# Transposed system masked by VectorE instead of turned on TensorE, and small products moved in TensorE's order

### Which function is being tuned?

```python
def chunked_gated_delta_rule(q, k, v, g, beta):      # chunks of 64; the kernel takes 4 of 128
    ...
    decay = exp(where(incl, gc[..., :, None] - gc[..., None, :], -inf))
    k_beta = k * beta[..., None]
    lower = where(strict, einsum('bnhid,bnhjd->bnhij', k_beta, k) * decay, 0.0)
    sol = triangular_solve(eye + lower, rhs, lower=True, unit_diagonal=True)
    ...
    qk = einsum('bnhid,bnhjd->bnhij', q, k) * decay
```

### Which lines change?

`turn_lower` (four transposes on TensorE) and `lower_turned` (its copy by ScalarE) go. In their place VectorE multiplies the key-key product, which is symmetric and still in its bank, with the transposed decays `du`, in two operations between `split(3, 0)` and `queries`. The factors of the rows that are missing in it are multiplied in by the two masks `pairs_x` and `halves_x`, which were copies. The S5 matrices' transposes move from eighth 12 to 13, behind `output_norm`; the S5 inputs 1, 2 and 3 join other small products at eighths 29, 44 and 57, and `level_x` of 2 and 4 moves one eighth back.

```diff
-    def turn_lower(j):
-        pe.wait_ge(k.lm, count(j, 1, 1))
-        pe.wait_ge(k.kb, count(j, 2, 2))
-        for n in range(NT):
-            mm = pe.transpose(ps[6][:, n * P:(n + 1) * P], k.dl[:, n, :], ident)
-        mm.then_inc(k.ltr, 1)
...
-        until(12)
-        if j: s5_matrices(j)
         until(13)
         if l: output_norm(l)
+        if j: s5_matrices(j)
...
-        until(28)
-        if j: turn_lower(j)
         until(29)
-        if j: keys_queries(j)
-        until(31)
-        if j: s5_inputs(j, 1)
+        if j: keys_queries(j); s5_inputs(j, 1)
         until(36)
         if j: level_x(j, 1)
         until(39)
         if j: level_p(j, 1)
-        until(43)
-        if j: level_x(j, 2)
         until(44)
-        if j: s5_inputs(j, 2)
+        if j: level_x(j, 2); s5_inputs(j, 2)
...
-        until(56)
-        if j: level_x(j, 4)
-        until(58)
-        if j: s5_inputs(j, 3)
+        until(57)
+        if j: level_x(j, 4); s5_inputs(j, 3)
...
-    def lower_turned(j):                                   # ScalarE
-        act.wait_ge(k.ltr, count(j, 1, 1))
-        wait(act, k.lx, count(j, 0, 6))
-        wait(act, k.og, count(j, 0, 2))
-        act.activation(k.lt[:, :, :], ps[6][:, :].rearrange("p (n c) -> p n c", n=NT), ACT.Copy).then_inc(k.lt_s, 1)
...
+    def transposed_system(j):                              # VectorE
+        dve.wait_ge(k.pm, count(j, 3, 4))
+        wait(dve, k.orn, count(j, 0, 1))
+        wait(dve, k.lx, count(j, 0, 6))
+        for r, c in ((slice(0, 2 * B), B), (slice(2 * B, 3 * B), 3 * B)):
+            tt(k.lt[r, :, c:P], chunked(ps[7][:, :])[r, :, c:P], k.du[r, :, c:P], ALU.mult).then_inc(k.lt_s, 1)
...
     def queries(j):
         dve.wait_ge(k.kq, count(j, 1, 1))
-        dve.wait_ge(k.pm, count(j, 3, 4))
+        dve.wait_ge(k.lt_s, count(j, 2, 2))
...
         for r in (B, 3 * B):
-            dve.tensor_copy(k.xb5[r:r + B, :, :], blocked(ps[2])[r:r + B]).then_inc(k.xm, 1)
+            tt(k.xb5[r:r + B, :, :], blocked(ps[2])[r:r + B],
+               k.hk[r:r + B, 2, :].unsqueeze(2).to_broadcast([B, NT, B]), ALU.mult).then_inc(k.xm, 1)
...
         split(3, 0)
-        if j: queries(j)
+        if j: transposed_system(j); queries(j)
         split(3, 1)
```

More of the change, by code:

```diff
@@ L318, in build @@
             sems("kscale", "vtr", "vb_s", "ktr", "kb", "kk")
-        k.kq, k.pm, k.lm, k.qkt, k.ltr, k.lt_s = \
-            sems("kq", "pm", "lm", "qkt", "ltr", "lt_s")
+        k.kq, k.pm, k.lm, k.qkt, k.lt_s = \
+            sems("kq", "pm", "lm", "qkt", "lt_s")
         k.tu_s, k.lx, k.xm, k.lp, k.tus, k.wt = \
@@ L986, in pairs_x @@
     def pairs_x(j):
-        wait_apart(k, pe, k.lt_s, count(j, 1, 1))
+        wait_apart(k, pe, k.lt_s, count(j, 2, 2))
         wait_apart(k, pe, k.tus, count(j, 7, 17))
@@ L1560, in mixer @@
             end_of(2)
-            if j: lower_turned(j)
             end_of(3)
@@ L2054, in halves_x @@
         dve.wait_ge(k.lx, count(j, 6, 6))
-        dve.tensor_copy(k.th[2 * B:P, :, :], blocked(ps[2], 2 * B)[2 * B:P]).then_inc(k.xm, 1)
+        tt(k.th[2 * B:P, :, :], blocked(ps[2], 2 * B)[2 * B:P],
+           k.hk[2 * B:P, 2, :].unsqueeze(2).to_broadcast([2 * B, NT, 2 * B]), ALU.mult).then_inc(k.xm, 1)
     def halves_p(j):
```

### Where does the old version spend its time?

The page is one execution under the profiler, slowest core; times in us unless marked ns, Lnnn a source line. Parts: engine busy times, 40 slices in busy tenths (PEclk is TensorE's granted clock), DMA queues, the critical chain, the costliest instruction groups (busy, mean ns, idle before and its releaser), DMA issues.

```text
span 2102.2 us, 32600 instructions
## 1 busy us (share of the span) xinstructions
PE 2073.2 (99%) x12076; PEld 1689.6 (80%) x12076; DVE 1247.6 (59%) x1739; ACT 804.9 (38%) x1055; POOL 739.6 (35%) x555
## 2 busy tenths in 40 slices
PE   7999999999999999999999999999999999999998
PEld 6789888888787787877878778777778888888886
DVE  6543243348789597895978959776433435454333
ACT  5433232354343443434434344353242222222223
POOL 0000000028577475774757757567201000100000
PEclk9999999999999999999999999999999999999999
DMA  8244343443433434334343343443356565553334
GB/s 257 62 125 132 104 130 90 116 118 99 115 101 101 118 93 116 100 101 118 94 115 101 102 117 95 114 116 101 105 165 203 173 187 151 175 151 110 115 122 148
DMA packets 382899, 260.52 MB, mean 124 GB/s; under 512 B 23769, under 2 KB 351810, under 8 KB 382146
## 3 DMA queue, kind: packets, MB, share of 16 engines
q1 hardware_dynamic: 364146, 203.16, 35.0%
q0 software_dynamic: 11408, 43.00, 5.9%
q10 hardware_dynamic: 7232, 12.72, 1.6%
HBM read 223.17 MB, written 27.28 MB: 119 GB/s over the span
## 4 chain that ended last, share of the span: by engine, by line
PE 94%; DVE 2%; DMA 2%; ACT 1%; issue 1%; POOLq 0%; ACTq 0%; DVEq 0%
PE bank L450 29%; PE bank L452 28%; PE bank L451 28%; PE bank L1089 1%; PE bank L848 1%; PE bank L863 1%; PE bank L971 1%; PE bank L983 1%; DMA yst<-s_out 1%; DMA raw<-in_w_kv_mem_dram 0%; PE bank L1038 0%; PE bank L1027 0%; DVE cpad L1919 0%; PE bank L1079 0%; PE bank L1080 0%
## 5 line engine op out<-in xcount | busy, mean ns | idle before, releaser
L450 PE MATMUL bank<-uh,wh 128*128 128x512 f32 x2048 | 828.0, 404 | 3.0 <-DVE wl L444 2.7
L452 PE MATMUL bank<-uh,wl 128*128 128x512 f32 x2048 | 799.3, 390 | 0.0
L451 PE MATMUL bank<-ul,wh 128*128 128x512 f32 x2048 | 799.0, 390 | 0.0
L444 DVE TENSOR_TENSOR wl<-raw,wh 128x1024 fp32r<-128x1024 f32 x352 | 473.0, 1346 | 497.5 <-ACT wh L436 495.3
L436 ACT ACTIVATE wh<-raw 128x1024 fp32r<-128x1024 f32 x352 | 370.4, 1058 | 545.6 <-DMA raw<-in_w_in_dram 169.1
L450 PEld LDWEIGHTS bank<-uh,wh 128*128 128x128 f32 x2048 | 384.7, 188 | 91.5 <-issue 10.7
L452 PEld LDWEIGHTS bank<-uh,wl 128*128 128x128 f32 x2048 | 384.4, 188 | 83.5
L451 PEld LDWEIGHTS bank<-ul,wh 128*128 128x128 f32 x2048 | 385.2, 188 | 74.7 <-issue 2.9
L616 POOL DMA_DIRECT2D gated_c<-ox x8 | 4.3, 543 | 377.7 <-DVE ox L1780 377.7
L657 POOL TENSOR_TENSOR hr<-tcos,gr 128x512 f32<-128x512 f32 x32 | 51.5, 1608 | 189.7 <-DVE gi L2107 189.5
L450 PE MATMUL bank<-gh,wh 128*128 128x512 f32 x256 | 100.9, 394 | 0.0
(11 more groups left out here) (341 smaller groups left out, 2767.1 us busy)
## 6 DMA issues: line engine op xcount, KB each, us to landing
raw<-in_w_in_dram SPq DMA_DIRECT2D x224, 512.0 KB, 3.7
raw<-in_w_kv_mem_dram SPq DMA_DIRECT2D x32, 512.0 KB, 4.0
raw<-in_w_out_dram SPq DMA_DIRECT2D x32, 512.0 KB, 3.6
gates<-gk ACTq DMA_DIRECT2D x48, 256.0 KB, 4.2
gates<-gates POOLq DMA_DIRECT2D x24, 512.0 KB, 4.5
raw<-in_s_w_glu_dram SPq DMA_DIRECT2D x16, 512.0 KB, 3.9
raw<-in_w_br_c_dram SPq DMA_DIRECT2D x16, 512.0 KB, 4.0
raw<-in_w_br_a_dram SPq DMA_DIRECT2D x16, 512.0 KB, 3.9
```

The source lines that it names most:

```text
L444: dve.tensor_tensor(k.wl[slot][:, c], k.raw[slot][:, c], k.wh[slot][:, c].bitcast(F32), ALU.subtract).then_inc(k.w_lo, 1)
L450: pe.matmul(o, ah, bh, start=start, stop=False)
L451: pe.matmul(o, ah, bl, start=False, stop=False)
L452: return pe.matmul(o, al, bh, start=False, stop=stop)
```

### How fast was the old version?

| What | us |
|---|---|
| Time, median of 3 runs | 2104.29 |
| Profiled execution: its own time, its span | 2103.91, 2102.2 |
| TensorE busy | 2073.2 (99%) |
| VectorE busy | 1247.6 (59%) |
| ScalarE busy, GpSimd busy | 804.9 (38%), 739.6 (35%) |
| One steady head, from its small products to those of the next | 131.3 |
| Adjacent projection products, start to start | 0.23 |
| Head's `output_norm` (L1059), its start to the start of the projection product behind it | 731.06 to 731.52 |
| Projection product ahead of `turn_lower`, and the second one behind it (starts) | 753.57, 754.48 |
| VectorE L2007, mask of 128x512: length; start to start of the next | 0.68; 0.60 |
| VectorE L2028, mask of 128x128: length; start to start of the next | 0.28; 0.20 |
| TensorE idle before L959 (last head only) | 1.36 |
| TensorE idle before L450 at 1420.67 in the last head, ended by VectorE's `wl` | 1.55 |

### What was predicted before the run?

TensorE, busy 99% of the span, was taken to bound the kernel. Steady heads 9 us, first 0.8, last 1.0, less 8 x 0.15, gave about +9.5: 2113.8 us; predicted 2113, with 2106 to 2118 8 times in 10.

### Did it help?

The kernel now needs 0.69% more time.

The changed kernel takes 2118.35 us (median of 4 runs, 2117.3 to 2119.78) where the kernel before takes 2104.1 (2103.46 to 2104.36): a ratio of 1.0069, 95% interval 1.0057 to 1.0081. It is slower, as forecast, but by 14.3 us where 9 were forecast, just above the stated range. In the profiled execution (span 2117.1 us) TensorE is busy for 2071.8 us, 1.4 less than before; its waits have grown.

What follows compares the result with a forecast made beforehand.

Steps and rivals of the forecast that it cites:

- six steady heads: Forecast that TensorE ends up 1.5 us late in each of these heads, 9 us in all.
- Where TensorE would wait: Two thin waits for VectorE: low half, ending 760.26, wanted 761.16; first level's mask, ending 770.93, wanted 771.38.
- The held output root: Later S5 transposes make ScalarE's copy, taken ahead of the output root, 1.0 us late; VectorE's reciprocal waits for that root.
- The new masks: Two masks on VectorE, 384 and 128 elements a row: 0.47 + 0.20, about 0.1 for the wait behind, 0.8 us.
- What TensorE saves: Per head, 0.6 us by eighth 32 and some 0.15 later; four transposes 0.45, each join 0.05 to 0.1.
- The margin: At the level 1 mask: about 0.3 us to spare, against a mask forecast to come 1.8 us later.
- the first head: Forecast 0.8 us late: no output root ahead, but hardly a margin.
- the last head: Forecast 1.0 us late: it already waits for the low half, its 1.36 us wait at the transposes merely moving there.

### Why the direction was right and the size was not

**Main cause.** In each steady head the change delays VectorE by 2.47 us ahead of its first-level mask, for which TensorE had only 0.39 us to spare (2.47 less the 2.08 that TensorE came late). All that is more than the margin goes into the head: 2.0 us of 131.3. Two delays make the 2.47 up: 1.35 us because ScalarE makes the output root, for which VectorE waits, behind the copies of the S5 matrices, which now come later; and 1.1 us from the two masks that VectorE makes for the transposed system. With the S5 matrices' transposes put back ahead of the output norm the kernel took 2110.65 us, with the transposed system back on TensorE and ScalarE 2109.29 us, with both undone and only the small products regrouped 2103.12 us, against 2118.35 with all and 2103.5 to 2104.1 before. The six steady heads make 12.3 of the 14.9 us between the two profiled executions.

**Where TensorE would wait: right.** I had named two thin margins, the low half of the weights wanted at eighth 32 and the first level's mask. A steady head of the changed kernel has just these two new waits, 1.00 and 1.27 us, and nothing is lost behind them.

**The held output root: right in mechanism, too small by a quarter.** The S5 transposes now stand behind the output norm, so ScalarE's copies wait for them, and the root and VectorE's reciprocal come later with the copies. I put this at 1.0 us; the reciprocal came 1.35 us later. The failing step was taking 0.46 us for the output norm ahead of the transposes. That is the time from its start to the start of the next projection product, but that product was itself held. TensorE's timeline of before:

```profile
731.06 1.02 PE L1059 MATMUL bank<-lt,cst 128*128 128x512 f32 x2
731.52 0.79 PE L450 MATMUL bank<-uh,wh 128*128 128x512 f32 x1
732.15 0.39 PE L451 MATMUL bank<-ul,wh 128*128 128x512 f32 x1
```

The held product lasted 0.79 us, and the one behind it started 1.09 us after the norm. Less one step of 0.23, the norm takes 0.86 us of TensorE. In the changed kernel, with the transposes right behind it, they start 0.86 later (733.22 to 734.08). With 0.86 the transposes end at about 729.8 + 1.38 + 0.86 = 732.0, against the copy's 730.76: 1.3. The Trainium skill, page "FP8 and Floating Point Precision", section "TensorE Precision Notes", states that true FP32 takes four passes through the array; the trace comes near it, 0.86 against 0.23 us for a product of the same size in reduced precision, 3.7 times. That ScalarE's order carries the delay was shown by exchanging two of its steps: with the root ahead of the copies the kernel took 2110.1 us, as with the transposes at their old place. The Trainium skill, page "PSUM — Partial Sum Buffer", section "Engine vs sequencer instructions", says that ScalarE's queue is strict first in, first out; the trace agrees, as ScalarE stood idle for 1.23 us at the copy, though the root's input had been made before the transposes.

**The new masks: too small.** I put them at 0.8 us, as 0.67 of work and 0.1 of waiting. The work was mis-sized: the two masks took 0.86 us, with 0.11 of waiting behind them. So from the low half ahead of them to the mask of the queries 0.97 us were added (1.31 to 2.28 by starts; before, this mask started at 760.18), and 0.14 more came on the way to the first-level mask: 1.1 us. With the masks kept and the root not held, that mask came 1.08 us later. What the last 0.14 is I didn't separate; single operations on the way had other lengths than before (the next low half 1.60 instead of 1.21, the one after it 1.22 instead of 1.43).

**What TensorE saves: right ahead of the waits, too large behind them.** I expected 0.6 us by eighth 32; by the key-query products it was 0.51. But I gave 0.05 to 0.1 us to each join of small products, and the joins alone were worth 0.12 us a head for three. Behind the first level I took off 0.15 us a head, and it was 0.07 (2.08 to 2.01). The savings decide little anyway: ahead of a wait, an engine that arrives earlier only waits longer.

**The margin: right.** About 0.3 was forecast, 0.39 it was.

**The sum.** The terms (9 + 0.8 + 1.0 - 1.2) give 9.6 us; between the two profiled executions it was 14.9. For six steady heads I had 9 us, less 0.15 each for savings behind the first level; they lost 12.3 together, and this is most of what was missed.

For the first head I had 0.8, less 0.15, and counted from the start of the program it ended 1.07 us later. This head has no output root, so the masks alone act. From the low half behind the S5 copies to the first-level product it took 31.86 us before and in both kernels without the masks, and 32.99 to 33.01 in the changed kernel and in both others with them: 1.13 to 1.15 us, with no margin. The low half itself hadn't moved (476.94 and 476.90 us). Counted from the head's start it seems later, as the head began 0.64 us earlier while ScalarE waited longer for the weights from memory; ScalarE's timelines, before and then after:

```profile
464.82 1.06 ACT L436 ACTIVATE wh<-raw 128x1024 fp32r<-128x1024 f32 x1 [1.71 <-DMA raw<-in_w_in_dram]
...
468.77 1.07 ACT L1474 ACTIVATE bs<-bank 128x512 fp32r<-128x512 f32 x2
```

```profile
464.75 1.06 ACT L436 ACTIVATE wh<-raw 128x1024 fp32r<-128x1024 f32 x1 [2.24 <-DMA raw<-in_w_in_dram]
...
468.82 1.09 ACT L1458 ACTIVATE bs<-bank 128x512 fp32r<-128x512 f32 x2
```

For the last head I had 1.0 and the trace shows 1.56, but for another reason than mine. Its root wasn't delayed (the reciprocal comes 11.18 us into the head both times), as ScalarE there reaches the S5 copies only when the transposes are done either way. TensorE's wait of 1.36 us at the transposes became one of 1.57 at the key-query products, the one for the low half grew from 1.55 to 1.87, and at eighth 32 the head stood where it had stood before (39.50 and 39.52 us from its start). What it lost are some eight products at half clock, told below. With ScalarE's two steps exchanged, where no product ran at half clock, this head lost nothing against before, so that my term had the right sign was luck.

**The two delays aren't additive.** Alone the held root cost 0.90 and the masks 0.67 us a head, together they cost 2.01: the margin is spent once. I had added them before subtracting the margin, which was right.

### What carries over to other kernels?

Before giving work to an engine that is 59% busy, look at the stretch and not at the share: here VectorE's longest pause in the 52 us from its reciprocal on was 0.39 us, and its deadline at the first level left 0.39 us to spare. Several delays share one margin, so the first may look cheap and the second costs in full. Moving one small product on the busiest engine also moves whatever stands behind its consumer in that consumer's order, so follow the order of the second engine and of the third. The cost of a product is read to the second product behind it, as the first may itself be held.

### What did the runs show of the hardware?

In the last head of the changed kernel TensorE waits 1.57 and 1.87 us, the second wait ending 7.6 us behind the first, and then, though it is busy again, its granted clock falls. Windows over TensorE: stretch, length, busy time, clock, share and rate of the DMA.

```profile
1435.00:1436.00 1.00, 1.00 (x4) 0.60 1.14 366
1436.00:1437.00 1.00, 1.00 (x3) 0.50 0.75 253
1437.00:1438.00 1.00, 1.00 (x4) 0.50 0.00 0
```

The clock of 0.50 is the 1.2 GHz level, ahead of and behind it stands 2.4 GHz (1.00). The timeline shows it in the products, here 0.43 us from start to start instead of 0.23:

```profile
1436.17 0.63 PE L451 MATMUL bank<-ul,wh 128*128 128x512 f32 x1
1436.59 0.63 PE L452 MATMUL bank<-uh,wl 128*128 128x512 f32 x1
1437.02 0.63 PE L450 MATMUL bank<-uh,wh 128*128 128x512 f32 x1
```

Seven steps of 0.43 us, and one each side that is partly so long, make 1.6 us more than at 0.23, all that the last head lost. These are single profiled executions; whether the clock falls in each run isn't shown. The kernel with the S5 matrices put back at eighth 12 shows the same (waits of 1.51 and 1.87 us, its last head 115.16 us to `weights`). The Trainium skill, page "TensorE: Matmul & The Clock Gate", section "Wait — 56ns, not 53.3ns?", gives 426.7 ns from start to start for 512 columns while the array is cold and 215.7 once warm; the first agrees with the trace, the second is a little below the 0.23 here. The kernel with ScalarE's two steps exchanged had nearly the same two waits in that head (1.47 and 1.87 us) and no product at half clock; its last head reached `weights` in 113.54 us, against 115.18 in the changed kernel and 113.62 before. Of the three kernels with the new masks two show the lower clock, of the three without (waits of 1.36 to 1.42 and 1.55 to 1.59 us) none. So such waits may or may not be followed by a lower clock; what tells the cases apart stays open.

A short wait costs more than its idle time says. At eighth 32 the trace counts 1.00 us, but the product starts 1.39 us behind the one ahead of it (763.66 to 765.05) instead of 0.23, which is 1.16 more, since products otherwise overlap (each is recorded as 0.39 long, with 0.23 from start to start); the next then comes 0.30 behind instead of 0.23.
